# Hybrid attention, convolution and cross-attention layer on eight cores: squares on ScalarE, convolution weights built late, the second x block placed between attention blocks, LayerNorm in a new order

### Which function is being tuned?

```python
def reference(x, mem, positions, ...):          # x (4, 4096, 1024) float32
    h = rmsnorm(x, norm_g)
    proj = h @ w_in                             # 1024 -> 6912 columns
    (q, k, v, g_attn, u_conv, g_conv, q_cross, g_cross, merge) = jnp.split(proj, SPLIT_POINTS, axis=-1)
    # A: 128-token sliding window, 8 query heads, 2 kv heads, ALiBi, a sink per head
    a = sliding_window_attention(q, k, v, positions, attn_sinks)
    y_attn = (a * jax.nn.silu(g_attn)) @ w_o_attn
    # B: GLU -> causal depthwise conv of width 31 -> LayerNorm over 512 channels -> silu
    c = conformer_conv(u_conv, b_glu, w_dw, b_dw, ln_g, ln_b)
    y_conv = (c * jax.nn.silu(g_conv)) @ w_pw + b_pw
    # C: 4 heads into 256 normalised memory tokens
    m = memory_cross_attention(q_cross, rmsnorm(mem, mem_norm_g), w_mem_kv)
    y_cross = (m * jax.nn.silu(g_cross)) @ w_o_cross
    gates = jax.nn.sigmoid(merge).reshape(B, S, 3, 1024)
    merged = gates[:, :, 0] * y_attn + gates[:, :, 1] * y_conv + gates[:, :, 2] * y_cross
    return rmsnorm(x + merged @ w_out, final_norm_g)
```

### What was edited?

- Squares: x blocks 1 to 3 and the memory tokens are squared by ScalarE, in pieces of two (memory: four) of the eight channel chunks, at places between its exponentials.
- The convolution weights Lw are built by GpSimd in eight instructions, after the memory tokens are normed, instead of in one instruction after the first weight loads.
- The positions come as part of the constants, in one load that is issued first on SyncE's queue instead of two on ScalarE's; w_q, w_v and w_ga are asked for one x piece earlier, x block 1 one w_ga piece earlier.
- TensorE runs 48 small matmuls by ones before the first k matmul and 15 between the first k matmuls; their result is not used.
- The k and q matmuls of x block 1 stand between attention blocks 0 to 3 on TensorE, and VectorE's work for them likewise.
- A one-element activation (`table`) ahead of Silu, Ln and Sigmoid groups makes ScalarE load the table there.
- One GLU unit more is ahead of the first convolution; the LayerNorm's gating of a chunk comes after the next chunk's subtraction and scaling.
- The output projection waits for each merged chunk by itself, and block 12 does the last chunk of both halves at the end; rows 14 and 15 are scaled and stored in halves, one of them from GpSimd's queue.

```diff
...
+            def warm(n):
+
+                for _ in range(n):
+                    e.matmul(bank(7, 0, 128), lhsT=ones_bf, rhs=ones_bf, start=True, stop=True)
+
             def stats_unit(bi, b):
...
                         k.then_inc(S("bank%d" % kb), 1)
-                    if bi == 0:
-                        e.wait_ge(S("sqA"), piece_of[0][kc] + 1)
-                    else:
-                        e.wait_ge(S("sqP"), kc + 1)
+                    e.wait_ge(S("sqA"), SQ_AT(bi, kc))
                     s = e.matmul(bank(sb), lhsT=ones_bf, rhs=sqx[bi][:, kc, :], start=kc == 0, stop=kc == KC - 1)
+                    if bi == 0 and kc in (1, 3, 5):
+                        warm(5)
                 s.then_inc(S("bank%d" % sb), 1)
 
...
-                    for kc in range(KC):
-                        ins = e.matmul(bank(zb + nh), lhsT=merged[tg][:, kc, ti * 128:(ti + 1) * 128], rhs=wout[nh][:, kc, :],
-                                       start=kc == 0, stop=kc == KC - 1)
-                    ins.then_inc(S("bank%d" % (zb + nh)), 1)
+
+                steps = [(nh, kc) for nh in range(2) for kc in range(KC)]
+                if t == 12:
+                    steps = [(nh, kc) for nh in range(2) for kc in range(KC - 1)] + [(0, KC - 1), (1, KC - 1)]
+                for nh, kc in steps:
+                    if ti == 0:
+                        e.wait_ge(S("merged"), 8 * tg + kc + 1)
+                    ins = e.matmul(bank(zb + nh), lhsT=merged[tg][:, kc, ti * 128:(ti + 1) * 128], rhs=wout[nh][:, kc, :],
+                                   start=kc == 0, stop=kc == KC - 1)
+                    if kc == KC - 1:
+                        ins.then_inc(S("bank%d" % (zb + nh)), 1)
 
 
             e.wait_ge(S("ones"), 1)
+            e.wait_ge(S("consts"), 16)
+            warm(48)
...
-            for c, b in ((0, 7), (1, 1), (2, 2)):
-                raw_q(0, c, b)
+            raw_q(0, 0, 7)
+            raw_q(0, 1, 1)
+            halo_stats(0)
+            raw_q(0, 2, 2)
             raw_q(0, 3, 3)
...
-            halo_stats(0)
             v_unit(0, 4)
             halo_unit(5)
             scores(0)
@@ -585,14 +601,16 @@
                 ga_unit(0, c)
             attend(0)
             scores(2)
+
+            raw_k_and_stats(1, 7, 6)
             attend(1)
             scores(3)
+            raw_q(1, 0, 6)
+            raw_q(1, 1, 7)
             attend(2)
+            raw_q(1, 2, 6)
+            raw_q(1, 3, 7)
             attend(3)
-
-            raw_k_and_stats(1, 0, 1)
-            for c, b in ((0, 2), (1, 3), (2, 6), (3, 7)):
-                raw_q(1, c, b)
             scores(4)
             v_unit(1, 6)
 
@@ -650,14 +668,16 @@
                 glu(0, c)
             for c in range(4):
                 gc_unit(0, c)
+            glu(1, 0)
             for tg in range(NTG):
                 nx = tg + 1
                 for c in range(4):
                     conv(tg, c)
-                    if nx < NTG:
-                        glu(nx, c)
-                    else:
-                        qc_unit(0, c, side4())
+                    n = 4 * tg + c + 5
+                    if n < 16:
+                        glu(n // 4, n % 4)
+                    elif n > 16:
+                        qc_unit(0, n - 17, side4())
                 ln_stats(tg)
                 if nx == NTG:
                     cross_scores(0)
...
+            def table(func):
+
+                tables[0] += 1
+                act(spare[:, tables[0]:tables[0] + 1], epsT[:, 0:1], func)
+
+            def piece_squares(bi, p):
+                k0, k1 = pieces[bi][p]
...
+                act(sqx[bi][:, k0:k1, :], xs[bi % 2][:, k0:k1, :], AF.Square).then_inc(S("sqA"), 1)
+
+            def mem_squares(p):
+                e.wait_ge(S("memT"), 16)
+                act(memn[:, 4 * p:4 * p + 4, :], memT[:, 4 * p:4 * p + 4, :], AF.Square).then_inc(S("sqm"), 1)
+
             def gate(unit, out, signal):
                 e.wait_ge(*banks.full(unit))
                 act(out, bank(banks.place[unit][0]), AF.Silu).then_inc(S(signal), 1)
 
             def ga_gates(tg):
                 for c in range(4):
+                    if c == 0:
+                        table(AF.Silu)
                     if c == 0 and tg >= 2:
                         e.wait_ge(S("gA"), 4 * tg - 4)
                     gate(("ga", tg, c), sgT[tg % 2][:, c, :], "sga")
+                table(AF.Ln)
 
             def exps(B):
                 for kcb in range(2):
...
-            e.dma_start(out=consts, in_=consts_d).then_inc(S("consts"), 16)
-            e.dma_start(out=posi, in_=pos_d).then_inc(S("pos"), 16)
-            for p, (k0, k1) in enumerate(pieces[0]):
-                e.wait_ge(S("x0_%d" % p), 16)
-                act(sqx[0][:, k0:k1, :], xs[0][:, k0:k1, :], AF.Square).then_inc(S("sqA"), 1)
+
+            e.wait_ge(S("eps"), 1)
+            table(AF.Ln)
+            for p in range(len(pieces[0])):
+                piece_squares(0, p)
             e.wait_ge(S("consts"), 16)
             act(esink, consts[:, C_SINK:C_SINK + 4], AF.Exp).then_inc(S("esink"), 1)
-            e.wait_ge(S("eps"), 1)
             rstd_of(("ss", 0), rstd[0][:, 0:TG], TG, 0)
             e.wait_ge(S("xh"), 16)
             act(sqh, xh, AF.Square).then_inc(S("sqh"), 1)
             rstd_of("ssh", rstd[0][:, TG:TG + HALO], HALO, 1)
             exps(0)
             exps(1)
+            piece_squares(1, 0)
             ga_gates(0)
+            piece_squares(1, 1)
+            piece_squares(1, 2)
+            piece_squares(1, 3)
             inverse(0)
             exps(2)
+            rstd_of(("ss", 1), rstd[1], TG, 2)
             inverse(1)
             exps(3)
+            piece_squares(2, 0)
+            piece_squares(2, 1)
             inverse(2)
-            rstd_of(("ss", 1), rstd[1], TG, 2)
+            piece_squares(2, 2)
+            piece_squares(2, 3)
             inverse(3)
             exps(4)
 
...
+                if B in (5, 6):
+                    piece_squares(3, B - 5)
+                if B == 7:
+                    piece_squares(3, 2)
+                    piece_squares(3, 3)
+                if B in (9, 10):
+                    mem_squares(B - 9)
                 if bl == 3 and B < 15:
                     exps(B + 1)
             inverse(15)
...
                 gc_gate(0, c)
+            tanh(1, 0)
 
             for tg in range(NTG):
                 nx = tg + 1
                 for c in range(4):
                     conv_out(tg, c)
-                    if nx < NTG:
-                        tanh(nx, c)
+                    n = 4 * tg + c + 5
+                    if n < 16:
+                        tanh(n // 4, n % 4)
+                table(AF.Ln)
                 ln_factor(tg)
                 if nx == NTG:
                     cross_exps(0)
+                table(AF.Silu)
                 for c in range(4):
                     if nx < NTG:
                         gc_gate(nx, c)
                     else:
                         gx_gate(0, c)
                     swish(tg, c)
+            table(AF.Ln)
 
             for H in range(16):
                 tg, hd = H // 4, H % 4
@@ -901,9 +960,12 @@
                 if H + 1 < 16:
                     cross_exps(H + 1)
...
@@ -913,6 +975,8 @@
 
 
             for t in range(12, 15):
+                if t == 12:
...
+            act(zbuf[15][:, TG:], zg, AF.Identity, scale=rsf[:, 15:16]).then_inc(S("rowA"), 1)
 
 
...
@@ -1083,6 +1147,9 @@
                 e.wait_ge(S("lnsub"), n + 1)
                 e.wait_ge(S("rsl"), tg + 1)
                 tt(y, y, rsl, ALU.mult).then_inc(S("lnmul"), 1)
+
+            def ln_gated(tg, c):
+                n = 4 * tg + c
                 e.wait_ge(S("swish"), n + 1)
                 e.wait_ge(S("sgc"), n + 1)
...
             take("halo", vtok[:, 0, :], bank(b, 128, 256), "khalo")
 
-            for B in range(3):
-                sums(B)
-                attended(B)
             for p in range(len(pieces[1])):
                 raw(1, p)
+            sums(0)
+            attended(0)
+            k_scaled(1)
+            sums(1)
+            attended(1)
+            normed(1, (0, 1))
+            q_scaled(1, 0)
+            q_scaled(1, 1)
+            sums(2)
+            normed(1, (2,))
+            attended(2)
+            normed(1, (3,))
+            q_scaled(1, 2)
+            normed(1, (4, 5))
+            q_scaled(1, 3)
             sums(3)
-            k_scaled(1)
-            q_scaled(1, 0)
+            normed(1, (6, 7))
             attended(3)
-            for c in range(1, 4):
-                normed(1, (2 * c - 2, 2 * c - 1))
-                q_scaled(1, c)
-            normed(1, (6, 7))
             v_out(1)
             normed(2, range(KC))
...
             e.wait_ge(S("aT0"), 1)
-            for c in range(4):
-                glu(0, c)
+            for n in range(5):
+                glu(n // 4, n % 4)
 
             for tg in range(NTG):
-                nx = tg + 1
```

(145 more changed lines are left out.)

### Where does the old version spend its time?

The page is one execution under the profiler, slowest core; times in us unless marked ns, Lnnn a source line. Parts: engine busy times, 40 slices in busy tenths (PEclk is TensorE's granted clock), DMA queues, the critical chain, the costliest instruction groups (busy, mean ns, idle before and its releaser), DMA issues.

```text
span 731.2 us, 10889 instructions; the slowest of 8 cores (716.3 to 731.2 us)
## 1 busy us (share of the span) xinstructions
PE 657.2 (90%) x3536; PEld 289.3 (40%) x3536; DVE 336.9 (46%) x515; ACT 288.3 (39%) x473; POOL 116.8 (16%) x145
## 2 busy tenths in 40 slices
PE   1557888999989999988899899999999999999985
PEld 0232333344434444433344344444444444444432
DVE  3981557554523455454443333334444444444435
ACT  2107344557423546545777722212222222222214
POOL 3491035000000000000200031122211222222210
PEclk9978899999999999999799999999999999999999
DMA  7958050091092422320799094021003000311112
GB/s 180 160 190 115 1 152 22 0 141 35 8 187 71 96 55 68 92 60 0 121 161 174 7 115 60 0 87 59 29 30 144 30 29 30 144 59 57 58 57 116
DMA packets 25830, 58.53 MB, mean 80 GB/s; under 512 B 3376, under 2 KB 15920, under 8 KB 23856
## 3 DMA queue, kind: packets, MB, share of 16 engines
q0 software_dynamic: 9344, 27.79, 21.6%
q1 hardware_dynamic: 16144, 29.83, 14.0%
q10 hardware_dynamic: 288, 0.22, 0.1%
HBM read 62.09 MB, written 8.39 MB: 96 GB/s over the span
## 4 chain that ended last, share of the span: by engine, by line
PE 71%; DVE 11%; ACT 8%; issue 5%; DMA 2%; SPq 1%; DVEq 0%; ACTq 0%
PE psum L313 39%; PE psum L551 11%; PE psum L569 7%; ACT arena L701 6%; DVE arena L939 5%; PE psum L490 4%; DVE arena L947 3%; PE psum L405 2%; DVE arena L943 2%; ACT L701 2%; SPq L1409 1%; DMA arena<-pos 1%; PE psum L410 1%; PE psum L521 1%; PE psum L332 1%
## 5 line engine op out<-in xcount | busy, mean ns | idle before, releaser
L313 PE MATMUL psum<-arena 128*128 128x512 bf16 x1664 | 386.6, 382 | 3.2 <-ACT arena L701 2.9
L313 PEld LDWEIGHTS psum<-arena 128*128 128x128 bf16 x1664 | 161.2, 98 | 208.8 <-issue 22.7
L701 ACT ACTIVATE arena<-psum 128x512 bf16<-128x512 f32 (+1 forms) x260 | 146.2, 594 | 231.5 <-PE psum L313 175.5
L939 DVE TENSOR_TENSOR arena<-psum,arena 128x512 f32<-128x512 f32 (+2 forms) x143 | 106.5, 746 | 158.7 <-PE psum L551 60.3
L701 ACT ACTIVATE arena<-arena 128x512 f32<-128x512 f32 (+5 forms) x111 | 76.6, 696 | 117.2 <-DVE arena L939 110.0
L1289 POOL TENSOR_TENSOR arena<-arena 128x512 f32<-128x512 f32 (+4 forms) x80 | 89.1, 1127 | 193.9 <-DVE arena L947 133.6
L939 DVE TENSOR_TENSOR arena<-arena 128x512 f32<-128x512 f32 (+2 forms) x104 | 65.3, 628 | 111.0 <-ACT arena L701 101.5
L551 PE MATMUL psum<-arena 128*128 128x512 bf16 x384 | 98.5, 379 | 0.0
L701 ACT ACTIVATE arena<-psum,arena 128x512 bf16<-128x512 f32 (+4 forms) x58 | 34.9, 649 | 67.7 <-PE psum L490 26.8
L569 PE MATMUL psum<-arena 128*128 128x512 bf16 x256 | 59.1, 387 | 2.6 <-DVE arena L939 2.6
L947 DVE SCALAR_TENSOR_TENSOR arena<-psum,arena 128x512 f32<-128x512 f32 (+2 forms) x52 | 37.0, 712 | 52.8 <-PE psum L551 44.2
(11 more groups left out here) (67 smaller groups left out, 221.1 us busy)
## 6 DMA issues: line engine op xcount, KB each, us to landing
arena<-win POOLq DMA_DIRECT2D x11, 1024.0 KB, 16.8
arena<-xtok SPq DMA_DIRECT2D x16, 512.0 KB, 5.1
arena<-xm SPq DMA_DIRECT2D x15, 512.0 KB, 7.1
arena<-arena SPq DMA_DIRECT2D x96, 67.5 KB, 2.1
out<-arena POOLq DMA_DIRECT2D x12, 512.0 KB, 3.0
arena<-wo POOLq DMA_DIRECT2D x3, 1024.0 KB, 29.3
arena<-arena SPq DMA_DIRECT2D x32, 67.4 KB, 2.0
arena<-win POOLq DMA_DIRECT2D x8, 256.0 KB, 12.0
```

What stands on the lines that cost most here:

```text
L313: ins = e.matmul(bank(b), lhsT=w[:, c, kc, :], rhs=src[:, kc, :], start=kc == 0, stop=kc == KC - 1)
L701: return e.activation(out=out, in_=in_, func=func, **kw)
L939: return e.tensor_tensor(out=out, in0=in0, in1=in1, op=op)
```

### How long did it take before?

| | before |
|---|---|
| median of 3 runs | 734.24 us (732.39 to 734.62) |
| the profiled execution: its own time | 732.87 us |
| its span on the slowest core (core 4); all cores | 731.2 us; 716.3 to 731.2 us |
| busy: PE / VectorE / ScalarE / GpSimd | 657.2 / 336.9 / 288.3 / 116.8 us |
| mean granted TensorE clock of core 4 | 0.968 |
| chain that ended last: PE / VectorE / ScalarE / issue | 71% / 11% / 8% / 5% |

### What was expected?

PE was taken to bound the kernel (busy 657 of 731 us), so only its idle or slow stretches could give time back. Gains 8 + 9 + 5 + 2 + 4 = 28 us; 734 - 28 = 706 us, range 696 to 719.

### Did it help?

The kernel now needs 6.4% less time.

The changed kernel takes 687.11 us (median of 4 runs, 686.33 to 687.2) against 734.43 us: a ratio of 0.9359, 95% interval 0.934 to 0.9377, that is 47 us faster. The forecast was 706 us, range 696 to 719.

A forecast was written before the change was run, and what follows sets the result against it.

The forecast's parts named there:

- The start: Before the first k: late weights build takes 7.6 us off the path, earlier bias tables about 2 us; 8 of 9.6 us counted.
- The first attention blocks: From 66 to 110 us: second x block's matmuls fill PE's gaps, 7 us; clock and undisturbed VectorE, 2 us.
- LayerNorm, tables and the GLU unit: From 303 to 350 us: overlapped chunks and early tables return about 5 of 8.1 us idle; extra GLU unit 2 us.
- The clock: First attention blocks, PE's granted clock 0.73 from 66 to 85 us: 2 us, counted together with undisturbed VectorE.
- The end: From 707 to 732 us: PE starting before the last merge and halves stored separately give about 4 us.
- The road to slower: Start and attention blocks: earlier weight loads delay first x pieces, ScalarE's squares hold up exponentials; about 738 us, slower 0.03.

### Why was the prediction right in direction and short by 19 us?

The change made the kernel 47 us faster because it took VectorE out of GpSimd's way at the start and filled or shortened TensorE's waits in the first attention blocks and at LayerNorm; with most of these waits went matmuls that ran at the lower clock. Three parts carry 34 of the 47 us; each was measured in a run of its own. Building the convolution weights late, alone in the kernel before, gained 13.4 us; putting the second x block back behind the fourth attention block cost 10.9 us; putting LayerNorm's gating back in its old order cost 10.1 us. The forecast was 28 us. By stages, 7 of the missing 19 us lie at the start (15.2 us gained, 8 forecast) and 7 between the GLU and the merge (14.4 gained, 7 forecast); some 3 us more come from the narrower spread of the cores.

1. *The start: 8 us forecast for the late weights and the early position table; the weights alone gave 13.4 us.* The reading that GpSimd's 7.13 us build stretched VectorE's multiplications was right, and 7.6 us was right for that collision. The failed step was to end the account there. VectorE, delayed, normed the halo just when GpSimd squared x block 1, and ten instructions took 10.1 us; with the weights late they were done before the squares began and took 3.6 us. The forecast took 1.6 us off because the weight loads fill the DMA engines. With the weights late alone nothing of that shows. In the changed kernel, which asks for w_q and w_v earlier, the halo's load takes 10.3 to 11.7 us instead of 3.2 to 5.5 and stands in the chain to the first scores: the first k ends 6.4 us earlier than with the weights late alone (17.1 against 23.5 us, medians), the first scores only 1.7 us (35.9 against 37.6). That the earlier loads slow the halo's is likely, but no run put them back. The forecast also read 9.48 us for five instructions as 1.9 us each; one instruction took 8.7 us and the others were quick. The Trainium skill says in SBUF — State Buffer, "Who interferes with whom", that VectorE in its 2-port modes contends with GpSimd for one pair of ports, which one of the two holds for a whole instruction while the other "fully blocks". The 8673 ns beside the 7.13 us build are of that size. That the multiplication ran in such a mode no run shows, and the profile has it begin 1.25 us before the build (17.69 and 18.94 us on core 4), so which of the two held the other up from the start stays open. The runs show the slowing, not the port.

2. *The first attention blocks: 7 us for TensorE's gaps, which the second x block's matmuls fill, and 2 us for the clock and a VectorE that squares no longer disturb.* The gaps were right in mechanism and are worth 10.9 us with the clock: with the second x block put back behind the fourth attention block, the stretch on core 4 has 13.5 instead of 7.0 us idle and a clock of 0.91 instead of 1.00. Moving the squares to ScalarE is worth 1 us or nothing (688.4 us with them back on GpSimd, against 687.1): there they cost VectorE 6 us in eight multiplications, off the path. That holds with the weights late. The second collision of item 1 was one with these squares, so with the weights early moving them might have gained more; no run did that.

3. *LayerNorm, tables and the GLU unit: 5 of 8.1 us of idle time for overlapped chunks and early tables, and 2 us for the GLU unit ahead of the first convolution.* The stage from the GLU to the merge gained 14.4 us. The failed step was to price two windows by idle time alone. The old gating order alone cost 10.1 us: on the slowest core 7.0 us of waits and 3.2 us in matmuls behind them that ran at half rate. The wait for the first convolution went from 3.1 us (core 4 before) to 0.6 us (core 1 after), and the stage before it grew by 0.5 us though it took in 3.5 us of GLU work more, so the extra unit is worth some 3.0 us; no run took it out alone. Without the early tables the kernel was about 2 us slower, which the runs barely tell from nothing.

4. *The clock: counted once, as part of 2 us.* This step ran through the sum: waits were priced by their idle time, and the matmuls behind them were not. A 512-column matmul takes 0.43 us behind such a wait and 0.22 us in a full stretch: 512 columns at 1.2 and at 2.4 GHz. That the waits are the cause was shown in the kernel before: small matmuls in nine of its stalls, with the waits and all else kept, made it 5.3 us faster, although the first of them delayed the start by 2.7 us. On the slowest cores the old work took 18 us less busy time on TensorE in the changed kernel. That is not 18 of the 47 us: the small matmuls alone gave back 4 to 18 us of busy time core by core, and 5.3 us of the kernel's time. Nor is the price sure: behind a wait of 2.6 us six of eight cores ran slowly, behind one of 2.8 us four, behind one of 5.3 us all eight. The Trainium skill names these two levels in TensorE: Matmul & The Clock Gate, "What's actually happening", which agrees. The Trainium skill says there that "the ramp penalty is <1% of a typical kernel span", of the ramp at a kernel's start; the waits inside this kernel are another case, and the small matmuls in them gave 0.7% of 734 us.

5. *The end: 4 us.* Right in the main: from the end of the merge to the last matmul 18.1 us became 13.8 us. Starting the output rows before the last merged chunk took away a wait of 2.6 us and 1.7 us of slow matmuls behind it (15.7 became 14.0 us on core 4). Behind the last matmul the changed kernel takes 8.8 us where it took 7.9 us (medians of the cores), so the end gained 3.4 us net and the halved rows show no gain; no run took them back alone.

6. *The road to slower: earlier weight loads that push the first x pieces back, and squares that hold up ScalarE's exponentials.* ScalarE's squares held up the scores of block 4 by 2.7 us, and nothing of that reached the end. The first x pieces were not pushed back, since the first k ends earlier than with the weights late alone; what came later was the halo (item 1).

The three measured parts, the end, the GLU unit, tables and squares add up to about 44 us. The rest, some 3 us, was not separated and is no more than the uncertainty of such a sum. The early position table, the matmuls by ones at the start and the earlier loads are in it: together they brought the first scores from 37.6 us, with the late weights alone, to 35.9 us.

### What carries over to other kernels?

When an engine is slowed by another's work, follow its delay to the next piece of work that the other engine does: one 7 us build cost 13 us, since it pushed VectorE into the squares that followed. Price a wait of TensorE by the wait and by the matmuls behind it at the lower clock; in the two places measured here that added about half again (2.7 us to 6.5, 3.2 us to 7.0), though not on every core where the wait was under 3 us. After a gain at the start, look again at what sets it: here it is now the load of the halo. Look at the longest instruction of a group before its mean is used.

### What did the runs show that was not expected?

- One multiplication on VectorE, 0.5 us otherwise, took 8.7 us beside one GpSimd instruction of 7.1 us. Beside GpSimd's squares, sixteen instructions of about 1.1 us, VectorE's became longer one by one (347 to 1024 ns and 746 to 1222 ns).
- Useless matmuls in stalls gained 5.3 us; 35 of them in a wait of 2.6 us made the matmuls behind it 1.7 to 1.9 us shorter, on cores where that wait had slowed them.
- The eight cores had spread over 14.9 us before and lie within 3.1 us after. The metric is the slowest, so part of the gain, about 3 us, is the narrower spread: the median core gained 42 us.
